# Attention heads in pairs that use the two halves of TensorE's array

### What is the reference?

```python
ATT_HEADS, ATT_KV, ATT_HD, ATT_BLOCK = 8, 2, 64, 128      # 4 heads share one key/value head

def gqa_softmax(q, k, v):
    s = jnp.einsum('bqkgd,bskd->bkgqs', q, k).astype(F32) * (ATT_HD ** -0.5)
    p = jax.nn.softmax(s, axis=-1).astype(v.dtype)
    return jnp.einsum('bkgqs,bskd->bqkgd', p, v)

# latent queries: blocks of 128 over 512 keys (context and latent), in both layers
# context queries: over the 256 context keys, in layer 0 alone
# merge: m = ga * (y_pool @ wa) + gb * (y_dn @ wb) + gc * (y_att @ wc);  gates = sigmoid(h @ w_gate)
```

### What was edited?

Two units form a pair `m`: one that uses rows 0 to 63 and one that uses rows 64 to 127, with the same queries and the same columns of `y`. Their scores are issued one right behind the other. The weighing goes over the key blocks once and gives, for each block, one matmul to each half of the output partitions. The two results stand in one bank as 128 partitions, and VectorE copies both with one instruction. `prob` has four buffers in place of two (a pad shrinks by as much), the signals for weighing done and taken count pairs, and ScalarE and VectorE do two units of a step in a row. The gate products between keep their number and their points.

```diff
--- before.py
+++ after.py
@@ -228,11 +228,11 @@
         pool_nat = sb("pool_nat", [P, TT, 2 * P], at=s)
         pool_mats = sb("pool_mats", [P, 2, 4, LAT], at=s)
         pooled = sb("pooled", [P, 2, 2, LAT], at=s)
-        prob = sb("prob", [P, 2, TOK], at=s)
+        prob = sb("prob", [P, 4, TOK], at=s)
         probT = sb("probT", [P, 2, TOK], at=s)
         w_pool = sb("w_pool", [P, 2, HD], at=s)
         ba_rowsT = sb("ba_rowsT", [P, TOK], at=s)
-        sb("pad_ba", [P, 2416], at=s)
+        sb("pad_ba", [P, 2416 - 2 * TOK], at=s)
         ba_raw = sb("ba_raw", [P, KD * P], at=s)
         ba_hi = sb("ba_hi", [P, KD * P], F32R, at=s)
         ba_lo = sb("ba_lo", [P, KD * P], F32R, at=s)
@@ -420,8 +420,8 @@
         prb = Signal("prob_ready", *NAT)
         ptr = Signal("prob_transposed", *NAT)
         pte = Signal("probT_ready", *NAT)
-        att = Signal("attention_done", *NAT)
-        ate = Signal("attention_taken", *NAT)
+        att = Signal("pair_attention_done", *[n // 2 for n in NAT])
+        ate = Signal("pair_attention_taken", *[n // 2 for n in NAT])
         bact = Signal("beta_ready", 1, 1)
         gact = Signal("log_ready", 1, 1)
         gab = Signal("dt_ready", 1, 1)
@@ -1122,26 +1122,31 @@
                     gates(pool_point(l, 2 * s + 1))
 
 
-                N = NAT[l]
-                for n in range(N + 1):
-                    if n < N:
-                        keys = slice(0, TOK) if n < 16 else slice(LAT, TOK)
+                pairs = NAT[l] // 2
+
+                def keys_of(m):
+
+                    return slice(0, TOK) if m < 8 else slice(LAT, TOK)
+
+                for m in range(pairs + 1):
+                    for e in range(2 if m < pairs else 0):
+                        n = 2 * m + e
                         act.wait_ge(nmx.sem, nmx.at(l, n + 1))
-                        act.activation(prob[:, n % 2, keys], ps[:, n % 2, keys], ACT.Exp,
-                                       bias=stat[:, n % 2, 1:2], scale=HD ** -0.5,
-                                       accum_out=stat[:, n % 2, 2:3]).then_inc(exq.sem, 1)
-                    if n >= 1:
-                        keys = slice(0, TOK) if n - 1 < 16 else slice(LAT, TOK)
-                        act.wait_ge(ptr.sem, ptr.at(l, n))
-                        if n >= 3:
-                            act.wait_ge(att.sem, att.at(l, n - 2))
-                        act.activation(probT[:, (n - 1) % 2, keys], ps[:, 2 + (n - 1) % 2, keys],
+                        act.activation(prob[:, n % 4, keys_of(m)], ps[:, e, keys_of(m)], ACT.Exp,
+                                       bias=stat[:, e, 1:2], scale=HD ** -0.5,
+                                       accum_out=stat[:, e, 2:3]).then_inc(exq.sem, 1)
+                    for e in range(2 if m else 0):
+                        act.wait_ge(ptr.sem, ptr.at(l, 2 * m - 1 + e))
+                        if m >= 2:
+                            act.wait_ge(att.sem, att.at(l, m - 1))
+                        act.activation(probT[:, e, keys_of(m - 1)], ps[:, 2 + e, keys_of(m - 1)],
                                        ACT.Copy).then_inc(pte.sem, 1)
-                    if n < N:
-                        gates(head_point(l, n))
-
-
-                act.wait_ge(ate.sem, ate.at(l, N))
+                    if m < pairs:
+                        gates(head_point(l, 2 * m))
+                        gates(head_point(l, 2 * m + 1))
+
+
+                act.wait_ge(ate.sem, ate.at(l, pairs))
                 act.wait_ge(pl4.sem, pl4.at(l, no // LAT))
                 for j in range(4):
                     act.wait_ge(ntp.sem, ntp.at(l, j + 1))
@@ -1658,37 +1663,39 @@
                     gates(pool_point(l, i))
 
 
-                N = NAT[l]
+                pairs = NAT[l] // 2
+
+                def keys_of(m):
+
+                    return slice(0, TOK) if m < 8 else slice(LAT, TOK)
 
                 def maximum(n):
-                    keys = slice(0, TOK) if n < 16 else slice(LAT, TOK)
+                    e = n % 2
                     vec.wait_ge(sco.sem, sco.at(l, n + 1))
-                    link(vec.tensor_reduce(stat[:, n % 2, 0:1], ps[:, n % 2, keys], AXX, ALU.max))
-                    vec.tensor_scalar(stat[:, n % 2, 1:2], stat[:, n % 2, 0:1], -(HD ** -0.5), None,
+                    link(vec.tensor_reduce(stat[:, e, 0:1], ps[:, e, keys_of(n // 2)], AXX, ALU.max))
+                    vec.tensor_scalar(stat[:, e, 1:2], stat[:, e, 0:1], -(HD ** -0.5), None,
                                       ALU.mult).then_inc(nmx.sem, 1)
 
-                def head_of(n):
-                    h = n % 8
-                    rows = slice((h // 4) * HD, (h // 4 + 1) * HD)
-                    return rows, h % 4, slice((n // 8) * P, (n // 8 + 1) * P)
-
-                for n in range(N + 2):
-                    if 1 <= n <= N:
-                        m = n - 1
-                        keys = slice(0, TOK) if m < 16 else slice(LAT, TOK)
-                        vec.wait_ge(exq.sem, exq.at(l, m + 1))
-                        link(vec.reciprocal(stat[:, m % 2, 3:4], stat[:, m % 2, 2:3]))
-                        vec.tensor_scalar(prob[:, m % 2, keys], prob[:, m % 2, keys], stat[:, m % 2, 3:4], None,
-                                          ALU.mult).then_inc(prb.sem, 1)
-                    if n < N:
-                        maximum(n)
-                    if n >= 2:
-                        m = n - 2
-                        rows, t, cols = head_of(m)
-                        vec.wait_ge(att.sem, att.at(l, m + 1))
-                        vec.tensor_copy(y[rows, 4 + t, cols], ps[rows, 4 + m % 2, 0:P]).then_inc(ate.sem, 1)
-                    if n < N:
-                        gates(head_point(l, n))
+                def normalize(n):
+                    e, p = n % 2, prob[:, n % 4, keys_of(n // 2)]
+                    vec.wait_ge(exq.sem, exq.at(l, n + 1))
+                    link(vec.reciprocal(stat[:, e, 3:4], stat[:, e, 2:3]))
+                    vec.tensor_scalar(p, p, stat[:, e, 3:4], None, ALU.mult).then_inc(prb.sem, 1)
+
+                for m in range(pairs + 2):
+                    if 1 <= m <= pairs:
+                        normalize(2 * m - 2)
+                        normalize(2 * m - 1)
+                    if m < pairs:
+                        maximum(2 * m)
+                        maximum(2 * m + 1)
+                    if m >= 2:
+                        vec.wait_ge(att.sem, att.at(l, m - 1))
+                        vec.tensor_copy(y[:, 4 + (m - 2) % 4, (m - 2) // 4 * P:((m - 2) // 4 + 1) * P],
+                                        ps[:, 4 + m % 2, 0:P]).then_inc(ate.sem, 1)
+                    if m < pairs:
+                        gates(head_point(l, 2 * m))
+                        gates(head_point(l, 2 * m + 1))
 
 
                 def sub_blocks(w):
@@ -2271,56 +2278,56 @@
                     gates(pool_point(l, 2 * s + 1))
 
 
-                N = NAT[l]
-
-                def head_of(n):
-                    h = n % 8
-                    rows = slice((h // 4) * HD, (h // 4 + 1) * HD)
-                    return rows, h % 4, slice((n // 8) * P, (n // 8 + 1) * P)
+                pairs = NAT[l] // 2
+                half = [slice(e * HD, (e + 1) * HD) for e in range(2)]
 
                 def scores(n):
-                    rows, t, cols = head_of(n)
-                    keys = slice(0, TOK) if n < 16 else slice(LAT, TOK)
+                    m, e = n // 2, n % 2
+                    keys = slice(0, TOK) if m < 8 else slice(LAT, TOK)
                     if n >= 2:
                         pe.wait_ge(exq.sem, exq.at(l, n - 1))
-                    pe.matmul(ps[:, n % 2, keys], y[rows, 4 + t, cols], kT[rows, keys], start=True,
-                              stop=True).then_inc(sco.sem, 1)
+                    pe.matmul(ps[:, e, keys], y[half[e], 4 + m % 4, m // 4 * P:(m // 4 + 1) * P], kT[half[e], keys],
+                              start=True, stop=True).then_inc(sco.sem, 1)
 
                 def turn_probs(n):
-                    k0 = 0 if n < 16 else 2
+                    e = n % 2
                     pe.wait_ge(prb.sem, prb.at(l, n + 1))
                     if n >= 2:
                         pe.wait_ge(pte.sem, pte.at(l, n - 1))
-                    for k in range(k0, TT):
-                        ins = pe.transpose(ps[:, 2 + n % 2, k * P:(k + 1) * P], prob[:, n % 2, k * P:(k + 1) * P], ident)
+                    for k in range(0 if n < 16 else 2, TT):
+                        ins = pe.transpose(ps[:, 2 + e, k * P:(k + 1) * P], prob[:, n % 4, k * P:(k + 1) * P], ident)
                     ins.then_inc(ptr.sem, 1)
 
-                def weigh(n):
-                    rows, _, _ = head_of(n)
-                    k0 = 0 if n < 16 else 2
-                    pe.wait_ge(pte.sem, pte.at(l, n + 1))
-                    if n >= 2:
-                        pe.wait_ge(ate.sem, ate.at(l, n - 1))
+                def weigh(m):
```

(35 more changed lines are left out.)

### What did one profiled run look like?

The page is one execution under the profiler, slowest core; times in us unless marked ns, Lnnn a source line. Parts: engine busy times, 40 slices in busy tenths (PEclk is TensorE's granted clock), DMA queues, the critical chain, the costliest instruction groups (busy, mean ns, idle before and its releaser), DMA issues.

```text
span 2310.2 us, 33776 instructions
## 1 busy us (share of the span) xinstructions
PE 2213.9 (96%) x12654; PEld 1863.6 (81%) x12654; DVE 1370.2 (59%) x2301; ACT 885.3 (38%) x1375; POOL 218.7 (9%) x287
## 2 busy tenths in 40 slices
PE   6999999999999999999999999999999998898998
PEld 3788878987558777888888888888889777788998
DVE  4787876634456447478875356555356555665554
ACT  2433322533444325343222243332235543455553
POOL 0001022000001200300011100000210001001001
PEclk8999999999999989999999999999999999899999
DMA  6455554323012205345554334444343311144555
GB/s 261 146 197 185 197 182 135 133 82 93 31 42 69 70 27 200 109 164 191 199 189 130 95 121 148 138 153 130 106 130 118 109 46 49 66 163 146 182 173 155
DMA packets 96913, 303.86 MB, mean 132 GB/s; under 512 B 10673, under 2 KB 17329, under 8 KB 95921
## 3 DMA queue, kind: packets, MB, share of 16 engines
q1 hardware_dynamic: 77520, 232.96, 31.0%
q0 software_dynamic: 18720, 69.21, 8.9%
q10 hardware_dynamic: 576, 0.34, 0.0%
HBM read 291.99 MB, written 10.49 MB: 131 GB/s over the span
## 4 chain that ended last, share of the span: by engine, by line
PE 56%; DVE 4%; ACT 2%; issue 1%; DMA 1%; DVEq 0%; ACTq 0%; SPq 0%
PE ps L2035 17%; PE ps L2036 16%; PE ps L2037 16%; DVE w_lo L1449 1%; PE ps L2286 1%; PE ps L2307 1%; PE ps L2401 1%; PE ps L2473 1%; PE ps L2404 1%; PE ps L2471 1%; PE ps L2412 1%; PE ps L2223 0%; PE ps L2295 0%; ACT w_hi L825 0%; DMA raw<-in_w_up 0%
## 5 line engine op out<-in xcount | busy, mean ns | idle before, releaser
L2035 PE MATMUL ps<-h_hi,w_hi 128*128 128x512 f32 (+1 forms) x2176 | 779.9, 358 | 30.8 <-DVE w_lo L1449 12.7
L2036 PE MATMUL ps<-h_lo,w_hi 128*128 128x512 f32 (+1 forms) x2176 | 761.7, 350 | 0.0
L2037 PE MATMUL ps<-h_hi,w_lo 128*128 128x512 f32 (+1 forms) x2176 | 761.2, 350 | 0.0
L1449 DVE TENSOR_TENSOR w_lo<-raw,w_hi 128x1024 fp32r<-128x1024 f32 (+2 forms) x416 | 475.3, 1146 | 462.8 <-ACT w_hi L825 458.0
L825 ACT ACTIVATE w_hi<-raw 128x1024 fp32r<-128x1024 f32 (+2 forms) x416 | 404.6, 974 | 613.5 <-DMA raw<-in_w_down 306.7
L2035 PEld LDWEIGHTS ps<-h_hi,w_hi 128*128 128x128 f32 x2176 | 419.1, 193 | 121.1 <-issue 43.0
L2037 PEld LDWEIGHTS ps<-h_hi,w_lo 128*128 128x128 f32 x2176 | 419.1, 193 | 52.1
L2036 PEld LDWEIGHTS ps<-h_lo,w_hi 128*128 128x128 f32 x2176 | 419.7, 193 | 48.9
L2035 PE MATMUL ps<-a_hi,w_hi 128*128 128x512 f32 (+1 forms) x1050 | 359.4, 342 | 9.4 <-DVE buf_b L1912 3.7
L2036 PE MATMUL ps<-a_lo,w_hi 128*128 128x512 f32 (+1 forms) x1050 | 357.2, 340 | 0.0
L2037 PE MATMUL ps<-a_hi,w_lo 128*128 128x512 f32 (+1 forms) x1050 | 357.0, 340 | 0.0
(11 more groups left out here) (259 smaller groups left out, 1829.2 us busy)
## 6 DMA issues: line engine op xcount, KB each, us to landing
raw<-in_w_up SPq DMA_DIRECT2D x176, 512.0 KB, 3.7
ada<-in_w_ada_t POOLq DMA_DIRECT2D x128, 512.0 KB, 3.8
raw<-in_w_down SPq DMA_DIRECT2D x64, 384.0 KB, 3.1
raw<-in_w_gate SPq DMA_DIRECT2D x48, 512.0 KB, 3.5
raw<-in_w_down SPq DMA_DIRECT2D x64, 320.0 KB, 2.9
raw<-in_w_proj SPq DMA_DIRECT2D x32, 512.0 KB, 3.4
raw<-in_w_merge SPq DMA_DIRECT2D x16, 512.0 KB, 3.7
raw<-in_w_out SPq DMA_DIRECT2D x16, 512.0 KB, 3.3
```

The lines of the kernel that those rows point to most:

```text
L1449: vec.tensor_tensor(w_lo[:, j % RING, 0:cols], raw[:, j, 0:cols], w_hi[:, j % RING, 0:cols].bitcast(F32), ALU.subtract).then_inc(s_lo, 1)
L2035: pe.matmul(out, wh, rows_hi[:, i, c], start=first, stop=False)
L2036: pe.matmul(out, wh, rows_lo[:, i, c], start=False, stop=False)
L2037: return pe.matmul(out, wl, rows_hi[:, i, c], start=False, stop=last)
```

### How long did it take before?

| | before |
|---|---|
| median of three runs | 2305.22 us |
| profiled execution | 2311.86 us, span 2310.2 us |
| granted TensorE clock, mean | 0.975 |
| TensorE busy | 2213.9 us (96%) |
| VectorE / ScalarE busy | 1370.2 us (59%) / 885.3 us (38%) |
| 588 to 704 us (attention of layer 0): TensorE, VectorE, ScalarE busy | 113.65, 61.50, 52.39 of 116.00 us, clock 1.00 |
| scores start to scores start, 512 keys (603.89 to 607.44 us) | 3.55 us |
| scores start to scores start, 256 keys (651.47 to 653.94 us) | 2.47 us |
| scores / turning / weighing, instructions | 96 / 160 / 320 |

### What did the forecast say?

The prediction took TensorE (96% busy) as the bound. Savings of 30 us (512 keys) and 9 us (256 keys), against about 2 us per layer for filling and draining, net about 35 us, gave 2270 us, range 2256 to 2287.

### What happened to the run time?

The edit saved 1.7% of the run time.

The changed kernel takes 2264.71 us (median of four runs, 2259.45 to 2271.8) where the kernel before, with a fourth run added, has a median of 2303.59 us: a ratio of 0.983, 95% interval 0.981 to 0.985, 38.9 us less. The profiled execution has a span of 2263.7 us at a mean granted clock of 0.98, 46.5 us less than the profiled execution before.

What follows compares the result with a forecast made beforehand.

Steps and rivals of the forecast that it cites:

- Taking the overlap from other stretches of the same trace: Attention weighing: alternating output halves take 62 ns an instruction, not 136, so a 512-key pair falls from 2.04 to about 1.03 us.
- Scores at 1.3 us a pair: Attention scores over 512 keys: a pair falls from 2.1 to about 1.3 us, minus 0.8, not fully halved.
- One switch fewer, 0.1 us a pair: TensorE in attention: one switch between kinds of work fewer per pair over 512 keys, minus 0.1 us.
- The sum: Attention pairs: 1.9 us each for 16 over 512 keys, 30 us; 1.1 each for 8 over 256 keys, 9 us.
- TensorE stays the limit inside the loop: Attention loop: a pair needs about 5.2 us of TensorE and 3.7 to 4.0 of VectorE, so TensorE remains the limit.
- Filling and draining, 2 us a layer: Attention's ends: the pipeline fills and drains by pairs, with two maxima and two exponentials in a row, costing about 2 us per layer.

### Why was the prediction right, and which of its steps were off?

**The outcome.** The prediction said 2270 us (2256 to 2287), mainly from matmuls in different halves of the array that run side by side. The kernel takes 2264.7 us where it took 2303.6. The main cause is that overlap: with everything in pairs but both units in the same half, the kernel took 2286.5 us, ratio 0.994 against 0.983, and scores and weighing of a pair over 512 keys were back at 1.91 and 1.89 us, from 1.06 and 1.02. The other part, about 15 us, is the pairing itself, since that variant still took 15.1 us less than the kernel before.

**Taking the overlap from other stretches of the same trace: right.** Weighing was forecast at 1.03 us for a pair from matmuls of the delta rule with alternating output halves (62 ns an instruction); it takes 1.02. The forecast set 62 against 136 ns, listed lengths divided by counts; from start to start it was 56 against 128 (1.80 us for 32, 1.02 for 8), about the same factor. The Trainium skill, in "TensorE: Matmul & The Clock Gate", part 3 on packing small matmuls, says that matmuls at different row or column tiles run concurrently. The traces agree for halves: 1.91 to 1.06 us is a factor of 1.80 for row halves, 1.89 to 1.02 one of 1.85 for column halves.

**Scores at 1.3 us a pair: too cautious.** It was argued that both passes of one unit come ahead of the other's, so that they couldn't overlap fully. The four instructions take 1.06 us, as two did before. The stretches that the forecast drew on already had this order: the delta rule's products alternate halves by matmul, which is two instructions in one half and then two in the other, and the gram products (`qkvT` with itself) do four and then four, at 60 ns an instruction. The 1.06 us holds where both units' scores are released together: where the second was released about 0.8 us after the first, the four took 1.84 us.

**One switch fewer, 0.1 us a pair: the mis-sized term.** Pairing without any overlap between halves brought a pair over 512 keys from 7.10 to 6.46 us, 0.64 less: 0.19 in the scores (2 x 1.05 to 1.91), 0.15 in the weighing (2 x 1.02 to 1.89), 0.21 in the turning (2 x 0.59 to 0.97), and 0.09 in the second gate unit (0.89 to 0.80). Two units had eight changes of the matmul's shape, and a pair has four (scores, gate products, weighing, then gate products and turning, which are both listed as 128*128), so by this estimate each change that went was worth 0.16 us. The Trainium skill, in "TensorEngine Tiling (Array Packing)", key properties, says that a change of the tiling mode drains TensorE. The 0.17 us for which the weight loads stand idle ahead of scores and turning in the timeline before fit that, but no run here separates a drain from other costs of a start.

**The sum.** 16 pairs at 2.36 us (forecast 1.9) and 8 at 1.49 (forecast 1.1) make 49.7 us where 39 were forecast. The attention of both layers became only 35.9 us shorter.

**"TensorE stays the limit inside the loop": wrong for layer 1, and missed.** The busy times of VectorE, 3.7 to 4.0 us against 5.2 of TensorE for a pair, were counted, but not the order in which it works. There VectorE's split of a gate weight waits for ScalarE's cast, which stands behind ScalarE's copies of the turned probabilities for two units; four waits of up to 3.5 us (12.4 in all) delayed the maxima, the exponentials and so every second pair's scores. With the splits placed one pair later, and nothing else changed, the attention of layer 1 took 40.9 us in place of 53.2 and the kernel 2246.8 us. With only the ends of the weight blocks shifted by one point it was 40.9 us again and 2255.3 us. So 12.3 us of the gain were there and lost. It is the pairing's order that made the waits, and the shorter step that made them cost time: before, no split waited in layer 1; with both units in the same half the four waits are there too (12.2 us), but at 6.49 us a pair only one pair's scores waited (0.94 us), and layer 1 took 55.4 us. A lower granted clock accounts for about 3.3 of the 12.3, an estimate that the last section works out. That the forecast came so near the time is luck: the steps were worth 49.7 us where 39 were forecast, and 12.3 of them were lost for a reason that the forecast didn't have.

**Filling and draining, 2 us a layer: too high, by little.** Without the waits, the pairs' savings would make layer 0 30.8 us shorter (8 x 2.36 + 8 x 1.49) and it is 30.2; layer 1 18.9, and it is 18.0 with the splits later. That leaves 0.6 and 0.9 us for filling and draining.

### What carries over to other kernels?

Small matmuls that use half of the array's rows or columns should stand next to one that uses the other half; alternate them one by one where both can be ready, since eight instructions in one half and then eight in the other kept less than half of the overlap (1.51 us against 1.02, with 1.89 for none). Group the same kind of work even where nothing overlaps, as each change of shape that went was worth about 0.16 us. When a change regroups a loop and its step on the busiest engine shrinks by a third, walk through the new orders of the other engines at the new pace: a wait between two of them (here a weight split that needs another engine's cast) costs almost nothing at 6.49 us a pair and takes most of the gain back when the step should be 4.77, and whether it is there may depend on how unrelated work divides.

### What did the runs show of the hardware that was not expected?

- The four score instructions in the order lower, lower, upper, upper half take 1.06 us, as long as two in one half. With eight and eight, the weighing keeps only a part of the overlap (1.51 us). In the kernel before, the gram products of the delta rule in layer 0 are issued as four instructions in one half and then four in the other, and 28 of them pass in 1.67 us (692.66 to 694.33), 60 ns each, where the weighing in one half needs 128 ns for the same 128 columns; so by this comparison four and four overlap in full. What sets how far the second group gets ahead stays open.
- A matmul's listed duration doesn't show the overlap: scores are listed at a median of 589 ns each in both kernels, over 96 instructions. Only the step from start to start does.
- Slower scores made layer 1's attention shorter: 50.2 us with both units' scores in the lower half, 53.2 with overlap. Both have the same waits for the casts. The time of two pairs is the same in both, 11.69 and 11.64 us. The difference seen is the granted clock, 1.00 in the first and 0.92 in the second, where it is a mix of the levels 1.2 and 2.4 GHz in two places, near 1820 us and in the last weighings:

```profile
1817.00:1822.00 5.00, 4.74 (x24) 3.26 (x26) 3.06 (x10) 3.52 (x10) 0.00 (x0) 0.74 0.09 15
1828.00:1840.00 12.00, 8.21 (x59) 6.49 (x57) 4.21 (x14) 4.18 (x9) 0.00 (x0) 0.72 0.00 0
```

Ahead of the first place TensorE had waited before several scores (0.94 us at 1817.26), ahead of the second for 2.70 us. The weighing at 1820.48 took 1.91 us to the next start in place of 1.02. An estimate from the rows: two pairs took 13.14 us (1811.19 to 1824.33) in place of 11.64, and the end, from the second last weighing on, 6.15 us in place of 4.34, together 3.3 us, enough for the whole difference of 3.0. The two variants without the waits for the cast (splits a pair later, block ends moved) kept 1.00. But so did two with them (both units' scores in one half, with and without the weighing), one of which waited 2.14 us ahead of the second last weighing. So what lowered the clock was not isolated.
